# Seven products of constants on TensorE between the router's logits and the first count of the chosen experts

### What does this kernel compute?

```python
def moe_swiglu(h, w_router, w1, w3, w2):
    logits = (h @ w_router).astype(jnp.float32)
    top_v, top_i = lax.top_k(logits, TOP_K)          # 2 of 8 experts
    top_w = jax.nn.softmax(top_v, axis=-1)
    combine = jnp.sum(jax.nn.one_hot(top_i, N_EXPERTS, dtype=jnp.float32) * top_w[..., None], axis=-2)
    combine = combine.astype(h.dtype)
    out = jnp.zeros_like(h)
    for e in range(N_EXPERTS):
        out = out + combine[..., e:e + 1] * swiglu(h, w1[e], w3[e], w2[e])
    return out
```

### Which lines change?

Seven calls of the same product of constants are put behind the last product of the logits, ahead of the wait for `mem`. They write bank 2, which the gather writes anew later. Nothing waits for them.

```diff
@@ -1991,6 +1991,7 @@
                     ins = nc.tensor.matmul(bank[4][:, c * E:(c + 1) * E], h32[:, k, c * P:(c + 1) * P], wrA[:, k, :],
                                            start=k == 0, stop=k == KC - 1)
             ins.then_inc(lg_done, 1)
+            keep_busy(7)
             pe.wait_ge(tokid_set, 1)
             pe.wait_ge(mem_done, 1)
             mem = rt[:, 7, :, :]
```

### Where does the old version spend its time?

How to read it: one execution, slowest core, us unless ns; L and a number is a source line. 1 busy time by engine, 2 the same in 40 slices (tenths; PEclk the granted TensorE clock), 3 DMA queues, 4 the chain that set the end, 5 groups by cost and what they waited for, 6 DMA issues and landing times.

```text
span 1645.0 us, 23408 instructions
## 1 busy us (share of the span) xinstructions
PE 1605.8 (98%) x7768; PEld 1322.4 (80%) x7768; DVE 1363.2 (83%) x1645; ACT 1121.0 (68%) x1387; POOL 102.9 (6%) x201
## 2 busy tenths in 40 slices
PE   8999999999999998999999999999999999999994
PEld 6977878888789787888788888888888888888883
DVE  7867867787677666889989989989989889989985
ACT  5666554434455564778778878778778788788783
POOL 1020010000002100800000000000000000000101
PEclk9999999999999998999999999999999999999998
DMA  9966557777468444899999999999999999999992
GB/s 385 415 227 230 180 203 297 280 279 272 177 257 359 152 169 157 307 374 352 381 379 362 390 369 366 398 378 372 379 372 368 395 367 377 380 371 374 387 393 91
DMA packets 76320, 523.25 MB, mean 318 GB/s; under 512 B 9365, under 2 KB 10590, under 8 KB 14559
## 3 DMA queue, kind: packets, MB, share of 16 engines
q1 hardware_dynamic: 73378, 512.83, 81.0%
q0 software_dynamic: 1728, 6.29, 1.0%
q10 hardware_dynamic: 1148, 3.28, 0.5%
HBM read 513.97 MB, written 8.40 MB: 318 GB/s over the span
## 4 chain that ended last, share of the span: by engine, by line
PE 92%; ACT 2%; DVE 2%; issue 2%; DMA 1%; POOL 0%; DVEq 0%; ACTq 0%; SPq 0%; POOLq 0%
PE ps L1538 28%; PE ps L1540 28%; PE ps L1539 28%; PE ps L1847 2%; ACT whi L335 1%; DVE wlo L343 1%; ACT vals L771 1%; PE ps L1702 1%; PE ps L1588 1%; PE ps L1722 0%; PE ps L2019 0%; DVE qk L1121 0%; PE ps L1564 0%; PE ps L2010 0%; PE ps L1725 0%
## 5 line engine op out<-in xcount | busy, mean ns | idle before, releaser
L343 DVE TENSOR_TENSOR wlo<-raw,whi 128x1024 fp32r<-128x1024 f32 x864 | 1010.8, 1220 | 147.5 <-ACT whi L335 147.1
L335 ACT ACTIVATE whi<-raw 128x1024 fp32r<-128x1024 f32 x864 | 863.9, 1053 | 197.9 <-PE ps L1540 186.1
L1538 PE MATMUL ps<-whi,hhi 128*128 128x512 f32 x1552 | 616.6, 397 | 3.4 <-DVE wlo L343 2.4
L1540 PE MATMUL ps<-wlo,hhi 128*128 128x512 f32 x1552 | 605.0, 390 | 0.0
L1539 PE MATMUL ps<-whi,hlo 128*128 128x512 f32 x1552 | 604.8, 390 | 0.0
L1538 PEld LDWEIGHTS ps<-whi,hhi 128*128 128x128 f32 x1552 | 291.4, 188 | 67.3 <-issue 4.3
L1540 PEld LDWEIGHTS ps<-wlo,hhi 128*128 128x128 f32 x1552 | 291.3, 188 | 62.2
L1539 PEld LDWEIGHTS ps<-whi,hlo 128*128 128x128 f32 x1552 | 291.7, 188 | 60.9 <-issue 3.3
L1538 PE MATMUL ps<-whi,ohi 128*128 128x512 f32 x432 | 173.2, 401 | 0.0
L1540 PE MATMUL ps<-wlo,ohi 128*128 128x512 f32 x432 | 168.9, 391 | 0.0
L1539 PE MATMUL ps<-whi,olo 128*128 128x512 f32 x432 | 168.4, 390 | 0.0
(11 more groups left out here) (244 smaller groups left out, 1038.6 us busy)
## 6 DMA issues: line engine op xcount, KB each, us to landing
raw<-in_w_moe SPq DMA_DIRECT2D x336, 1024.0 KB, 7.1
raw<-in_w_pre_moe SPq DMA_DIRECT2D x98, 1024.0 KB, 5.1
raw<-in_w_mod_units SPq DMA_DIRECT2D x48, 1024.0 KB, 7.6
y_rows<-qk SPq DMA_DIRECT2D x8, 512.0 KB, 8.2
y_rows<-wide ACTq DMA_DIRECT2D x4, 512.0 KB, 9.0
x<-in_x SPq DMA_DIRECT2D x2, 512.0 KB, 4.4
bias<-dist_scratch SPq DMA_DIRECT2D x1, 1024.0 KB, 11.8
xn_rows<-wide ACTq DMA_DIRECT2D x2, 512.0 KB, 4.7
```

The lines of the kernel that those rows point to most:

```text
L335: nc.scalar.activation(whi[:, home(s), part], raw[:, slot(s), part], ACT.Copy).then_inc(hi_done, 1)
L343: nc.vector.tensor_tensor(wlo[:, home(s), part], raw[:, slot(s), part], whi[:, home(s), part].bitcast(F32), ALU.subtract).then_inc(lo_done, 1)
L1538: nc.tensor.matmul(out, a_hi, b_hi, start=first, stop=False, **kw)
L1540: return nc.tensor.matmul(out, a_hi, b_lo, start=False, stop=last, **kw)
```

### How fast was the old version?

| | |
|---|---|
| median of 3 runs | 1647.98 us (1647.52 to 1648.61) |
| profiled execution | 1647.07 us, span 1645.0 us |
| mean granted TensorE clock | 0.992 |
| TensorE busy | 1605.8 us, 98% of the span |
| VectorE busy | 1363.2 us, 83% |
| ScalarE busy | 1121.0 us, 68% |
| chain that ended last | TensorE 92%, ScalarE 2%, VectorE 2%, issue 2%, DMA 1% |

### What did the forecast say?

A chain, not one engine, was taken to bound the kernel: logits, marks, counts, gather, first expert's operands. An earlier clock return saving about 1.7 us, of at most 2.4, gave 1646.3 us, range 1644.8 to 1648.3.

### What happened to the run time?

Run time stayed within half a per cent, down by 0.15%.

The changed kernel took 1645.47 us (median of 20 runs, 1643.21 to 1647.27), the kernel before 1647.82 us (20 runs, 1646.54 to 1648.90). The ratio is 0.9985, with an interval of 0.9979 to 0.9992: 2.35 us or 0.15% less. The profiled execution took 1645.81 us, span 1644.0 us, mean granted clock 0.992. The runs spread over 4.1 us after and 2.4 us before.

What follows compares the result with a forecast made beforehand.

Steps and rivals of the forecast that it cites:

- a clock term: In the router, TensorE kept busy regains its clock near the counts: likely whole or in part (0.7), likeliest saving about 1.7 us.
- the three products that release VectorE: In the counts behind the filled gap: an earlier clock rise saves about 0.6 us of their 1.4.
- a gather of 3.7 us: The gather's 32 records at the risen clock: about 3.7 us in place of 5.51, 1.8 us less.
- The most to be had: Counts and gather together, if the clock rises near the counts: 2.4 us less, or 0.15%.
- The overrun of the gap: Behind the logits: fourteen records take 3.1 us at 1.2 GHz against 3.00 idle, 0.1 us over at most.
- The way to a slower kernel: Clock rises early, falls across the counts, stays low through gather and gate row: 1650.4 us; slower by over 0.2%: 0.09.

### Why was the prediction right in its size, and wrong about where the time came from?

**The forecast.** 1646.3 us, a range of 1644.8 to 1648.3, most likely within 0.2%; measured were 1645.47 us, 2.35 us or 0.15% less. Direction and size held. The sum behind them did not, so that the time came out so near is in good part luck: a clock term put at 1.7 us gave about 0.5, and a term that was not in the sum gave more than 1 us.

**The main cause of the measured gain was missed: the place of TensorE's code.** The prediction looked for the gain in the router's stretch alone and did not read the last block. There, behind the loop over the experts and a jump over a branch that is not taken, TensorE stood 0.97 us after six products, with no engine and no transfer of data named as what it waited for. With 28 more instructions ahead of that block, in the router or in that branch, the gap is gone, which is worth 1.13 us from record to record. Shown by products that never run: seven of them in the branch gave 1646.49 us against 1648.20 us (ratio 0.9989, 0.9980 to 0.9999), on a chip where the change itself gave 1646.37 us. One there moved the gap (1.38 us, after five products; 1648.47 us against 1647.55), and 64, which are 256 instructions, brought it back nearly as it was (1.04 us, after six; 1647.95 us). The packets of code in the traces fit that step: 16384 bytes each, one for 257 instructions of TensorE on average in the kernel before. Of 38 such packets in that trace one goes with a wait in the open: the view of TensorE's waits over the whole span puts one wait down to "issue", the 0.97 us here. Behind the jump, 0.97 to 1.38 us lay in the open in the three traces with the gap. In all three such a packet starts 0.19 to 0.27 us behind the block's first product, and TensorE goes on 1.46 to 1.58 us behind its landing. That this packet is TensorE's code and that the wait is for it is inferred from these times, from the count of instructions for a packet and from the dependence on the place; no row names the engine that it is for.

**The clock's return gives a smaller part, in some executions only.** The prediction gave 0.7 to a gain from the clock, with 1.7 us as the likeliest case. That term was too large on average. In one profiled execution of the changed kernel the clock came back no earlier than before (0.54 in the stretch 658 to 660), and the first expert's product started at 662.97 us against 662.90. In another it was back by 654, and that product started at 660.59: 2.3 us earlier. The times sort in the same way: 7 of 31 executions of the change lie below 1644.5 us, and none of the kernel before, whose shortest took 1646.54. If those are the ones with the early return, an estimate from these numbers is 7/31 of 2.3 us, or 0.5 us, on average. That they are is not shown run by run, as only two executions of the change were traced. That the gap is gone doesn't make runs so short by itself: of 22 runs without the gap and without these products, 11 with products of eight columns in their place and 11 with seven that never run, none came below 1645.06 us. The one trace with products of eight columns speaks for the products' own work: alike up to them, it had the clock back only within 660 to 662 us, and its first expert's product started 2.7 us later than with the early return.

**What the clock is worth where it comes back was sized well.** Forecast were 0.6 us less for the three products that release VectorE, and a gather of 3.7 us; measured in the execution with the early return were 0.62 us less (1.67 us from the first count to the gather, against 2.29) and 3.84 us. The most to be had was put at 2.4 us; the first expert's product came 2.3 us earlier.

**The overrun of the gap** was put at 0.1 us at most. The records show none: the first count starts 0.32 us after the start of the step of VectorE that gives the marks, with the products and without them (653.94 less 653.62, 653.89 less 653.57).

**The way to a slower kernel,** an early rise and a fall again across the counts so that the whole gather runs at half clock (0.50), was in neither of the two traces of the change.

**The account.** 1.13 us of the gap, 0.2 us outside the profiled span and about 0.5 us of clock make 1.8 us, of 2.35 measured; with the 1.7 us that the products that never run gave as a whole in place of the first two it is 2.2. The intervals are about as wide as the rest, so it stays open whether anything else adds to it. How often the clock comes back early is known from the times only, with two traces of the change beside them.

### What carries over to other kernels?

When a small edit of the program moves the time by a microsecond, look in both traces for idle time with the releaser "issue" shortly behind jumps before crediting the edit; the same number of instructions in a branch that is not taken tells place from work. The products that filled the idle gap cost nothing here, as they ended with the wait. One profile doesn't tell what they give: two executions of one program differed by 2.4 us in where the stretch ended (660.59 and 662.97 us), so the times and clocks of many runs are needed. When the clock is the aim, the earlier idle time may count too: with 13 products in place of six ahead of the transposes, beside the seven, the kernel took 1643.94 us against 1648.20, and 7 of 11 runs lay below 1644.5 us, against 7 of 31 with the seven alone.

### What was not expected of the hardware?

What is most likely a wait for code lay open on TensorE in a kernel whose TensorE is busy 98% of its span, and it grew from 0.97 to 1.38 us when it came after five products behind the jump in place of six. The start of the product behind it stayed 2.6 to 2.8 us behind the block's first product (1620.92 less 1618.30 in the kernel before, 1622.57 less 1619.78 with one product in the branch, 1621.93 less 1619.24 with 64), which fits the packets of code that start 0.19 to 0.27 us behind that first product and last 0.89 to 1.10 us.

The part of the measured time that lies outside the profiled span also changed with the place of the code: 2.03 to 2.06 us on average in the kernel before, 2.04 with 256 instructions more, 1.80 to 1.81 in the runs of the change, 1.79 with seven products that never run, and 1.89 with one, which kept the gap (each is the mean of time less span over the runs whose spans are on record). Those 0.2 us are a part of the gain that no row of the trace shows; why they follow is open.
